# First stage of a one-core f32 network: modulation chunks in pairs around the first two FFN weight chunks

## The chip, the cores and the metric

One core of one Trainium2 chip runs the whole program. The metric is the device time of one execution in microseconds (us), lower is better. Engines are named as in the profile: PE is TensorE (PEld its weight loads), DVE VectorE, ACT ScalarE, SP SyncE, whose queue issues nearly all DMAs.

## What is computed

A network on 256 tokens of 1024 features: two layers of (FFN, token mixer, FFN), then two more mixers. Only the very first stage matters here, the modulation and the first half of the FFN of layer 0:

```python
mod = (jax.nn.silu(c) @ ada_w[l] + ada_b[l]).reshape(b_, N_SUB, 3, D_MODEL)
y = swiglu(modulate(x, mod[:, 0, 0], mod[:, 0, 1]), ffn_w13[l, 0], ffn_w2[l, 0])
# modulate(x, shift, scale) = x * (1 + scale) + shift
# swiglu(h, w13, w2): a, b = split(h @ w13); (silu(a) * b) @ w2
```

`shift` is a vector of 1024 values, the product of `silu(c)` with 1024 columns of `ada_w`, and `scale` is one more such vector. All is f32, and the products are wanted at nearly f32 accuracy.

## The kernel before, in words

**Layout.** Features lie on the partitions: the tokens `x` are 8 feature tiles (k or t = 0 to 7) of 128 x 256. All weights come from HBM as one stream of chunks of 1 MB (128 x 2048 f32), in the order of the list `order`, into a ring of RING = 8 places in SBUF. The list is written by the PE program as it is built: `take` enters a chunk that PE uses, `leave` one that another engine uses. SP issues the loads strictly in that order (L1424 to L1432); for chunk n it first waits until chunk n - 8, which had the same place, has been released (L1428). PE releases a weight chunk after its last product (L376), DVE an ada chunk after its second half has been read.

**Kinds of chunks.** An ada chunk holds 256 columns of `ada_w`, transposed. DVE multiplies each half with `silu(c)` and adds up along the row (`mod_half`, L2083 in the profile), so one chunk gives 2 feature tiles of one vector. Chunks 0 to 3 are the shift, 4 to 7 the scale (GATE = 8). A w13 chunk j holds 128 columns of the a half and 128 of the b half of `w13` for all 8 feature tiles; a w2 chunk holds 256 rows of `w2`.

**Products in halves.** For accuracy each operand is split into a rounded part (fp32r) and the rest. ACT makes the rounded part of a weight chunk (`whole`, L1479, tile whi_wk or whi_xa; four places, HALVES = 4), DVE the rest, over the chunk itself (`lows`, L2151, tile low). Tokens: `xhi` is the rounded modulated token, `xa` the unrounded one, `xlo` = xa - xhi. For each feature tile and each half of the columns PE makes three matmuls 128x128 by 128x256: whi x xhi, low x xhi, whi x xlo. So a w13 chunk is 8 x 2 x 3 = 48 matmuls, and a w2 chunk also 48.

**Order at the start.** SP: cond, ada chunks 0 and 1, cols (the biases), ada chunks 2 to 7, w13 0 (chunk 8, which waits for ada chunk 0), the tokens xt (L1437, after chunk 8), then w13 1, ada(1,0), w13 2, ada(0,8), w13 3, the table tab (L1439, after chunk 13), w2 0, ada(1,1), w13 4, w13 5, w2 1 and so on. ada(1,c) belongs to the next stage, ada(0,8) to the output gate of this one. DVE: all 8 ada chunks (after its definitions), then `modulation(0)` (aux = 1 + scale), then `modulate` (L2175): xhi of tiles 4 to 7, the low part of w13 0, xa of tiles 0 to 3, xlo of all tiles, the low parts of w13 1 and w13 2. ACT (`modulate`, L1517): whole(0) (w13 0), xhi of tiles 0 to 3, xa of tiles 4 to 7, whole(1), whole(2), whole(3). PE (`ffn`, L388): for w13 0 the products of tile after tile as xhi arrives, then the low ones, then those with xlo; from w13 1 on it waits for the low part of the whole chunk, and then runs its 48 matmuls without a wait.

**After that** ACT copies the tokens with a scale (ax), then per w13 chunk j computes the silu of the a half (`sil`), and runs `whole` for the chunk four further on. DVE per w13 chunk: silu times b (`hf`), rounded part and rest of h (`h`), then `lows` for the chunk three further on, then up to one or two ada chunks (`mod_part`). The program order is fixed on each engine: whoever waits holds back all that is behind it. What stands behind whole(3) on ACT is ax, sil(0), and so everything that DVE does from hf(0) on, the low part of w13 3 included:

```python
for c, (kind, j) in enumerate(FFN_ORDER):      # DVE, ffn: w13 0, w13 1, w13 2, w13 3, w2 0, ...
    if kind == "w13":
        eng.wait_ge(scalar_done, step("sil", m, j))
        ...
    if c + 3 < len(FFN_ORDER):
        lows(m, c + 3)
```

Of the kernel before, what the change touches and what calls it, by code (L numbers as in the profile page):

```python
# [90 lines left out]
def build(nc, stream, cond_in, cols_in, tab_in, wg_in, xt_in, ct_in, out, spread, marks):  # L91
# [3 lines left out]
    with ExitStack() as ctx:  # L95
# [52 lines left out]
        def step(*key):  # L148

            return marks[key][1] if marks else 1  # L150
# [21 lines left out]
        def bank(b, lo=0, hi=512):  # L172
            return PS[:, b, lo:hi]
# [16 lines left out]
        def tiles(ap, n):  # L190
            return ap.rearrange("p (t n) -> p t n", n=n)
# [149 lines left out]
        def _(eng):  # L341
# [41 lines left out]
            def leave(*tag):  # L383

                found[("chunk_no",) + tag] = ("", len(order))
                order.append(tag)

            def ffn(l, f):  # L388
# [3 lines left out]
                def take_halves(*tag):  # L392
# [4 lines left out]
                        eng.wait_ge(vector_done, step("low", m, c))  # L397
                    return whi(m, c), tiles(low[:, n % RING, :], 256)

                for p in range(12):  # L400
                    if p < FT // 2:
                        for j in (2 * p, 2 * p + 1):
                            hi, lo = take_halves("w13", l, f, j)
                            b = 4 + j % 3
                            if j >= 3:
                                eng.wait_ge(vector_done, step("h", m, j - 3))
                            if j == 0:
                                for k in range(KT):
                                    eng.wait_ge(*step_of("xh", m, k))
                                    for half in range(2):  # L410
                                        mm(bank(b, 256 * half, 256 * half + 256), hi[:, k, P * half:P * half + P], xhi[:, k, :], k == 0 and half == 0, False, free=True)
                                eng.wait_ge(vector_done, step("low", m, 0))
                                for k in range(KT):
                                    for half in range(2):
                                        mm(bank(b, 256 * half, 256 * half + 256), lo[:, k, P * half:P * half + P], xhi[:, k, :], False, False, free=True)
                                for k in range(KT):
                                    eng.wait_ge(vector_done, step("xl", m, k))
                                    for half in range(2):
                                        mm(bank(b, 256 * half, 256 * half + 256), hi[:, k, P * half:P * half + P], xlo[:, k, :], False, k == KT - 1, free=True)
                            else:  # L420
                                for half in range(2):
                                    o, at = bank(b, 256 * half, 256 * half + 256), slice(P * half, P * half + P)
                                    for k in range(KT):
                                        if m == 3 and j == 1 and half == 0 and k == 4:
                                            eng.wait_ge(vector_done, step("low2", m, 1))
                                        mm(o, hi[:, k, at], xhi[:, k, :], k == 0, False)
                                        mm(o, lo[:, k, at], xhi[:, k, :], False, False)
                                        mm(o, hi[:, k, at], xlo[:, k, :], False, k == KT - 1)
                            release()
                            found["ab", m, j] = found["chunk", held[0]]  # L430
                            c += 1
                            if j % 2 == 0 and late_ada(m, p):
                                leave("ada", m, late_ada(m, p))
# [968 lines left out]
                last[0].then_inc(tensor_done, 1)  # L1402
                done.named("fsum")

            for ch in range(GATE):
                leave("ada", 0, ch)
            for l in range(DEPTH):
                ffn(l, 0)
                norm_sums(3 * l)
# [8 lines left out]
        @block.sync  # L1418
        def _(eng):
            eng.dma_start(cond[:, :], cond_in[0:1, 0:D].partition_broadcast(P)).then_inc(cond_landed, 16)  # L1420
            mid = found["chunk_no", "w13", 1, 1, 4][1]
            wg_after = found["chunk_no", "gla_in", 0][1]
            rows = 0
            for n, tag in enumerate(order):  # L1424
                if tag == ("rounded",):
                    continue
                if n >= RING:
                    eng.wait_ge(*step_of("chunk", n - RING))  # L1428
                if tag[0] == "cond2":
                    eng.dma_start(ring[:, n % RING, :], cond_in[0:1, D:3 * D].partition_broadcast(P)).then_inc(landed[n % RING], 16)  # L1430
                    continue
                eng.dma_start(ring[:, n % RING, :], stream[rows if marks else 0]).then_inc(landed[n % RING], 16)  # L1432
                rows += 1
                if n == 1:
                    eng.dma_start(cols[:, :], cols_in).then_inc(params_in, 16)
                if n == GATE:
                    eng.dma_start(res[:, :, XS], xt_in.rearrange("(k p) t -> p k t", p=P)).then_inc(tokens_in, 16)  # L1437
                if n == GATE + 5:
                    eng.dma_start(tab[:, :], tab_in).then_inc(tables_in, 16)  # L1439
                if n == wg_after:  # L1440
                    eng.wait_ge(vector_done, step("q_read", MLA_H - 1))
                    eng.dma_start(wg, wg_in).then_inc(gates_in, 16)
                if n == mid:
                    eng.wait_ge(vector_done, step("oa_done", 4))
                    eng.wait_ge(vector_done, step("lh", 4, 2))
                    eng.dma_start(res[:, :, CS], ct_in.rearrange("(k p) t -> p k t", p=P)).then_inc(tokens_in, 16)
            for q in range(4):
                eng.wait_ge(vector_done, step("final", q))
                eng.dma_start(out.rearrange("(k p) t -> p k t", p=P)[:, 2 * q:2 * q + 2], tiles(ff_cen, 256)[:, 2 * q:2 * q + 2]).then_inc(out_stored, 16)
            eng.wait_ge(out_stored, 64)  # L1450
# [3 lines left out]
        def _(eng):  # L1454
# [24 lines left out]
            def whole(m, c):  # L1479

                n = of_ffn(m // 3, (m % 3) // 2, c)
                if c >= HALVES:
                    eng.wait_ge(*step_of("chunk", of_ffn(m // 3, (m % 3) // 2, c - HALVES)))
                elif m == 3:
                    eng.wait_ge(*step_of("chunk", of_ffn(0, 1, (29, 30, 31, 32)[c])))
                elif m:
                    eng.wait_ge(tensor_done, step("oa" if c < 3 else "acc", m - 1))
                eng.wait_ge(landed[n % RING], loads(n))
                act(whi(m, c), tiles(ring[:, n % RING, :], 256), ACT.Copy, "whole", m, c).then_inc(scalar_done, 1)
# [8 lines left out]
            def highs(m, i, scale, bias, kts):  # L1498

                for t in kts:  # L1500
                    act(xhi[:, t, :], i[:, t], ACT.Identity, "xh", m, t, scale=scale[:, t:t + 1], bias=bias[:, t:t + 1]).then_inc(scalar_done, 1)

            def tokens(m, i, scale, bias):

                for t in range(4, KT):
                    act(xa[:, t, XS], i[:, t], ACT.Identity, "xg", m, t, scale=scale[:, t:t + 1], bias=bias[:, t:t + 1]).then_inc(scalar_done, 1)
                found["xm_a", m] = found["xg", m, KT - 1]
# [9 lines left out]
            def modulate():  # L1517

                m, x = 0, aux[:, 0, :]
                whole(m, 0)  # L1520
                eng.wait_ge(tokens_in, 16)
                eng.wait_ge(vector_done, step("aux", m))
                highs(m, res[:, :, XS], x[:, 0:8], mod[:, 0, 0:8], range(4))
                tokens(m, res[:, :, XS], x[:, 0:8], mod[:, 0, 0:8])
                whole(m, 1)
                whole(m, 2)
                whole(m, 3)

# [530 lines left out]
        def _(eng):  # L2059
# [44 lines left out]
            def mod_part(m, ch):  # L2104

                for t in range(2):
                    mod_half(m, ch, t)
# [66 lines left out]

            def modulate():  # L2175

                m, x = 0, aux[:, 0, :]
                highs(m, res[:, :, XS], x[:, 0:8], mod[:, 0, 0:8])
                lows(m, 0)
                affine(xa[:, :, XS], res[:, :, XS], x[:, 0:8], mod[:, 0, 0:8], range(4))  # L2180
                low_tokens(m)
                lows(m, 1)
                lows(m, 2)

            def context(half):
# [640 lines left out]
                    tt(tiles(ff_cen, 256)[:, hs], tiles(ff_ax, 256)[:, hs], over(ff_rstd, 2), MUL, "final", q).then_inc(vector_done, 1)  # L2826

            eng.wait_ge(params_in, 16)
            for ch in range(GATE):
                mod_part(0, ch)  # L2830
            modulation(0)
            eng.wait_ge(tokens_in, 16)
            for l in range(DEPTH):
                ffn(l, 0)
# [186 lines left out]
```

## Time and profile before

| | us |
|---|---|
| median of three runs | 1774.16 (1772.45 to 1776.2) |
| the profiled execution, its own time | 1776.33 |
| its span in the trace | 1774.3 |
| PE busy | 1686.1 |
| DVE busy | 1323.5 |
| ACT busy | 777.0 |

The span is the time from the first to the last instruction in the trace of that one execution. Busy time counts overlapping pieces of an engine once. All matmuls are recorded under one helper line (L347), all ACT operations under L1459, and the DVE ones under L2068 (tensor_tensor), L2071 (tensor_scalar) and L2083 (the ada products), so they are told apart by their tiles.

### The profile page before, as it was taken

To read this page: it belongs to the slowest core of one execution; us is meant where nothing else is said; L and a number is where in the kernel's file an instruction comes from. 1 tells how busy PE (TensorE), PEld (TensorE's weight loads), DVE (VectorE), ACT (ScalarE), POOL (GpSimd) and SP (SyncE) were. 2 spreads that over 40 slices of the span, in tenths; PEclk is the share of its full clock that TensorE was granted. 3 is DMA by queue.
4 is the path that set the end of the run, shared out by engine and by line. 5 is a ranking of instruction groups with operands and counts; after the bars stand their busy time and mean duration, and the time that the engine had idled before them with its cause. 6 is when DMAs were issued, how large, how long until landed. Compare 5 with 4: busy or idle time off the path is not lost. (4 is left out here: it accounts for less than half of the span.)

```text
span 1774.3 us, 30736 instructions
## 1 busy us (share of the span) xinstructions
PE 1686.1 (95%) x13112; PEld 1512.1 (85%) x13112; DVE 1323.5 (75%) x1965; ACT 777.0 (44%) x997; POOL 6.3 (0%) x14
## 2 busy tenths in 40 slices
PE   2999989999999999999899999999999999999998
PEld 2999978888899989999798779999886555759898
DVE  7777788855877778998878557999767768567844
ACT  2433365323633354343753327343652345355354
POOL 0000000000000000000000000000000000000000
PEclk9999999999999999999999999999999999999999
DMA  9868536351577746885364435776153200223102
GB/s 390 340 270 305 207 108 246 133 202 63 203 305 285 282 180 271 321 316 198 119 227 155 179 128 207 273 279 229 48 213 143 95 34 15 107 95 143 48 24 96
DMA packets 48807, 331.92 MB, mean 187 GB/s; under 512 B 5256, under 2 KB 8480, under 8 KB 9376
## 3 DMA queue, kind: packets, MB, share of 16 engines
q1 hardware_dynamic: 47808, 326.79, 48.2%
q0 software_dynamic: 864, 3.17, 0.7%
q8 instruction: 104, 1.70, 0.4%
q14 instruction: 31, 0.25, 0.0%
HBM read 328.87 MB, written 1.07 MB: 186 GB/s over the span
## 5 line engine op out<-in xcount | busy, mean ns | idle before, releaser
L347 PE MATMUL ps<-xhi,low 128*128 128x256 f32 x2048 | 499.5, 283 | 4.2 <-ACT xhi L1459 4.2
L347 PEld LDWEIGHTS ps<-xhi,low 128*128 128x128 f32 x2048 | 360.5, 190 | 6.4 <-ACT xhi L1459 5.6
L347 PE MATMUL ps<-xhi,whi_wk 128*128 128x256 f32 x1072 | 298.5, 288 | 40.5 <-ACT xhi L1459 38.7
L347 PE MATMUL ps<-xlo,whi_wk 128*128 128x256 f32 x1072 | 291.5, 281 | 0.0
L1459 ACT ACTIVATE wk<-ps 128x256 f32<-128x256 f32 (+5 forms) x219 | 108.1, 503 | 386.8 <-PE ps L347 320.8
L1459 ACT ACTIVATE whi_wk<-ring 128x2048 fp32r<-128x2048 f32 x100 | 191.6, 1918 | 195.3 <-DMA ring<-in_stream_dram 145.2
L347 PEld LDWEIGHTS ps<-xhi,whi_wk 128*128 128x128 f32 x1072 | 203.5, 195 | 43.2 <-issue 41.8
L2068 DVE TENSOR_TENSOR low<-ring,whi_wk 128x2048 fp32r<-128x2048 f32 (+1 forms) x101 | 228.4, 2264 | 6.6 <-ACT whi_wk L1459 6.6
L347 PE MATMUL ps<-wk 64*64 64x64 f32 (+10 forms) x2712 | 210.3, 262 | 5.8 <-ACT wk L1459 4.3
L347 PEld LDWEIGHTS ps<-wk 64*64 64x64 f32 (+4 forms) x2712 | 162.3, 146 | 55.0 <-issue 29.5
L347 PEld LDWEIGHTS ps<-xlo,whi_wk 128*128 128x128 f32 x1072 | 197.9, 189 | 0.0
L347 PE MATMUL ps<-hhi,low 128*128 128x256 f32 x704 | 196.8, 280 | 0.0
L2083 DVE CUSTOM_DVE_ANT_0 ring<-ring,cond,cols 128x1024 f32<-128x1024 f32 x144 | 178.3, 1278 | 11.0 <-DMA cols<-in_cols_dram 10.9
L1459 ACT ACTIVATE wk<-wk 128x256 f32<-128x256 f32 (+9 forms) x154 | 94.6, 643 | 200.9 <-DVE wk L2074 154.9
L347 PE MATMUL ps<-xa,ring 128*128 128x256 f32 (+1 forms) x608 | 146.0, 396 | 3.4 <-DVE xa L2071 3.1
L2068 DVE TENSOR_TENSOR wk<-wk,ps 128x256 f32<-128x256 f32 (+2 forms) x130 | 57.9, 462 | 122.1 <-ACT wk L1459 108.6
L347 PE MATMUL ps<-hhi,whi_wk 128*128 128x256 f32 x528 | 148.0, 280 | 0.0
L347 PE MATMUL ps<-hlo,whi_wk 128*128 128x256 f32 x528 | 147.9, 280 | 0.0
L347 PEld LDWEIGHTS ps<-xa,ring 128*128 128x128 f32 x608 | 114.3, 191 | 30.1 <-issue 11.5
L347 PEld LDWEIGHTS ps<-hhi,low 128*128 128x128 f32 x704 | 132.2, 188 | 0.0
L2068 DVE TENSOR_TENSOR low<-ring,low 128x2048 fp32r<-128x2048 f32 x41 | 93.2, 2286 | 48.4 <-ACT low L1459 48.2
L347 PE MATMUL ps<-wk,tab 128*128 128x256 f32 (+3 forms) x370 | 96.6, 422 | 22.8 <-ACT wk L1459 19.9
(141 smaller groups left out, 2861.7 us busy)
## 6 DMA issues: line engine op xcount, KB each, us to landing
ring<-in_stream_dram SPq DMA_DIRECT2D x302, 1024.0 KB, 5.7
ring<-in_cond_dram SPq DMA_DIRECT2D x4, 1024.0 KB, 4.6
wk<-spread_dram POOLq DMA_DIRECT2D x4, 384.0 KB, 5.1
wk<-spread_dram POOLq DMA_DIRECT2D x2, 768.0 KB, 6.9
tab<-in_tab_dram SPq DMA_DIRECT2D x1, 1440.0 KB, 20.5
res<-in_xt_dram SPq DMA_DIRECT2D x1, 1024.0 KB, 17.5
res<-in_ct_dram SPq DMA_DIRECT2D x1, 1024.0 KB, 9.9
out_dram<-wk SPq DMA_DIRECT2D x4, 256.0 KB, 2.4
```

Source lines behind the costliest of these rows:

```text
L347: last[0] = nc.tensor.matmul(o, l, r, start=start, stop=stop, skip_group_check=free)
L1459: return nc.scalar.activation(o, i, f, **kw)
L2068: return do(v.tensor_tensor(o, a, b, op), *key)
L2083: return do(v.tensor_tensor_reduce(o, w, c, 1.0, bias, MUL, ADD, total), *key)
```

## The change

The 8 ada chunks of the first stage are taken in four pairs (p, p + 4), each of which gives shift and scale of two feature tiles. The stream becomes: ada 0, 4, 1, 5, w13 0, ada 2, 6, w13 1, ada 3, 7, and from chunk 10 on it is as before. cols is issued ahead of the stream, the tokens after chunk 1, tab after chunk 16. DVE makes aux for each pair; ACT makes xhi and xa of all 8 tiles; PE takes the products of w13 0 and w13 1 in the order of a hand-written list (`first_two`), and releases both chunks at the end of it. The number of matmuls is the same.

```diff
--- before.py
+++ after.py
@@ -397,8 +397,79 @@
                         eng.wait_ge(vector_done, step("low", m, c))
                     return whi(m, c), tiles(low[:, n % RING, :], 256)
 
+                def first_two():
+
+                    nos = []
+                    firsts = [True, True]
+
+                    def take_first(j, *before):
+
+                        for ch in before:
+                            leave("ada", 0, ch)
+                        take("w13", 0, 0, j)
+                        nos.append(held[0])
+
+                    def products(j, weights, tokens, k):
+
+                        for half in range(2):
+                            mm(bank(4 + j, 256 * half, 256 * half + 256), weights[:, k, P * half:P * half + P], tokens[:, k, :],
+                               firsts[j], tokens is xlo and k == KT - 1, free=True)
+                            firsts[j] = False
+
+                    def low_of(j):
+                        return tiles(low[:, nos[j] % RING, :], 256)
+
+                    take_first(0, 0, 4, 1, 5)
+                    eng.wait_ge(scalar_done, step("whole", 0, 0))
+                    for k in range(4):
+                        eng.wait_ge(scalar_done, step("xh", 0, k))
+                        products(0, whi(0, 0), xhi, k)
+                    eng.wait_ge(vector_done, step("low", 0, 0))
+                    for k in range(4):
+                        products(0, low_of(0), xhi, k)
+                    for k in (0, 1):
+                        eng.wait_ge(vector_done, step("xl", 0, k))
+                        products(0, whi(0, 0), xlo, k)
+                    take_first(1, 2, 6)
+                    for k in (4, 5):
+                        eng.wait_ge(scalar_done, step("xh", 0, k))
+                        products(0, whi(0, 0), xhi, k)
+                        products(0, low_of(0), xhi, k)
+                    for k in (2, 3):
+                        eng.wait_ge(vector_done, step("xl", 0, k))
+                        products(0, whi(0, 0), xlo, k)
+                    eng.wait_ge(scalar_done, step("whole", 0, 1))
+                    for k in range(6):
+                        products(1, whi(0, 1), xhi, k)
+                    for k in range(4):
+                        products(1, whi(0, 1), xlo, k)
+                    for ch in (3, 7):
+                        leave("ada", 0, ch)
+                    for k in (6, 7):
+                        eng.wait_ge(scalar_done, step("xh", 0, k))
+                        products(0, whi(0, 0), xhi, k)
+                        products(0, low_of(0), xhi, k)
+                        products(1, whi(0, 1), xhi, k)
+                    for k in (4, 5):
+                        eng.wait_ge(vector_done, step("xl", 0, k))
+                        products(0, whi(0, 0), xlo, k)
+                        products(1, whi(0, 1), xlo, k)
+                    eng.wait_ge(vector_done, step("low", 0, 1))
+                    for k in range(KT):
+                        products(1, low_of(1), xhi, k)
+                    for j in range(2):
+                        for k in (6, 7):
+                            eng.wait_ge(vector_done, step("xl", 0, k))
+                            products(j, whi(0, j), xlo, k)
+                        held[0] = nos[j]
+                        release()
+                        found["ab", 0, j] = found["chunk", held[0]]
+
                 for p in range(12):
-                    if p < FT // 2:
+                    if m == 0 and p == 0:
+                        first_two()
+                        c = 2
+                    elif p < FT // 2:
                         for j in (2 * p, 2 * p + 1):
                             hi, lo = take_halves("w13", l, f, j)
                             b = 4 + j % 3
@@ -1402,8 +1473,6 @@
                 last[0].then_inc(tensor_done, 1)
                 done.named("fsum")
 
-            for ch in range(GATE):
-                leave("ada", 0, ch)
             for l in range(DEPTH):
                 ffn(l, 0)
                 norm_sums(3 * l)
@@ -1418,6 +1487,7 @@
         @block.sync
         def _(eng):
             eng.dma_start(cond[:, :], cond_in[0:1, 0:D].partition_broadcast(P)).then_inc(cond_landed, 16)
+            eng.dma_start(cols[:, :], cols_in).then_inc(params_in, 16)
             mid = found["chunk_no", "w13", 1, 1, 4][1]
             wg_after = found["chunk_no", "gla_in", 0][1]
             rows = 0
@@ -1432,10 +1502,8 @@
                 eng.dma_start(ring[:, n % RING, :], stream[rows if marks else 0]).then_inc(landed[n % RING], 16)
                 rows += 1
                 if n == 1:
-                    eng.dma_start(cols[:, :], cols_in).then_inc(params_in, 16)
-                if n == GATE:
                     eng.dma_start(res[:, :, XS], xt_in.rearrange("(k p) t -> p k t", p=P)).then_inc(tokens_in, 16)
-                if n == GATE + 5:
+                if n == 2 * GATE:
                     eng.dma_start(tab[:, :], tab_in).then_inc(tables_in, 16)
                 if n == wg_after:
                     eng.wait_ge(vector_done, step("q_read", MLA_H - 1))
@@ -1517,12 +1585,24 @@
             def modulate():
 
                 m, x = 0, aux[:, 0, :]
+
+                def pair(p, *keys):
+
+                    eng.wait_ge(vector_done, step("aux", m, p))
+                    for key in keys:
+                        for t in (2 * p, 2 * p + 1):
+                            o = xhi[:, t, :] if key == "xh" else xa[:, t, XS]
+                            act(o, res[:, t, XS], ACT.Identity, key, m, t, scale=x[:, t:t + 1], bias=mod[:, 0, t:t + 1]).then_inc(scalar_done, 1)
+
+                eng.wait_ge(tokens_in, 16)
+                pair(0, "xh", "xg")
                 whole(m, 0)
-                eng.wait_ge(tokens_in, 16)
-                eng.wait_ge(vector_done, step("aux", m))
-                highs(m, res[:, :, XS], x[:, 0:8], mod[:, 0, 0:8], range(4))
-                tokens(m, res[:, :, XS], x[:, 0:8], mod[:, 0, 0:8])
+                pair(1, "xh", "xg")
+                pair(2, "xh")
                 whole(m, 1)
+                pair(2, "xg")
+                pair(3, "xh", "xg")
+                found["xm_a", m] = found["xg", m, KT - 1]
                 whole(m, 2)
                 whole(m, 3)
 
@@ -2174,12 +2254,31 @@
 
             def modulate():
 
-                m, x = 0, aux[:, 0, :]
-                highs(m, res[:, :, XS], x[:, 0:8], mod[:, 0, 0:8])
+                m, o, x = 0, mod[:, 0, :], aux[:, 0, :]
+
+                def pair(p):
+
+                    mod_part(m, p)
+                    mod_part(m, p + 4)
+                    eng.wait_ge(vector_done, done.count)
+                    ts(x[:, 2 * p:2 * p + 2], o[:, 8 + 2 * p:10 + 2 * p], 1.0, ADD, None, None, "aux", m, p).then_inc(vector_done, 1)
+
+                def low_pair(p):
+
+                    for t in (2 * p, 2 * p + 1):
+                        eng.wait_ge(scalar_done, step("xg", m, t))
+                        tt(xlo[:, t, :], xa[:, t, XS], xhi[:, t, :].bitcast(F32), SUB, "xl", m, t).then_inc(vector_done, 1)
+
+                pair(0)
+                low_pair(0)
                 lows(m, 0)
-                affine(xa[:, :, XS], res[:, :, XS], x[:, 0:8], mod[:, 0, 0:8], range(4))
-                low_tokens(m)
+                pair(1)
+                pair(2)
+                low_pair(1)
+                pair(3)
+                low_pair(2)
                 lows(m, 1)
+                low_pair(3)
                 lows(m, 2)
 
             def context(half):
@@ -2826,9 +2925,6 @@
                     tt(tiles(ff_cen, 256)[:, hs], tiles(ff_ax, 256)[:, hs], over(ff_rstd, 2), MUL, "final", q).then_inc(vector_done, 1)
 
             eng.wait_ge(params_in, 16)
-            for ch in range(GATE):
-                mod_part(0, ch)
-            modulation(0)
             eng.wait_ge(tokens_in, 16)
             for l in range(DEPTH):
                 ffn(l, 0)
```

## Rows read from the trace of the kernel before

**Rows 1.** Page: busy us (share of the span) and instructions.
```profile
PE 1686.1 (95%) x13112; PEld 1512.1 (85%) x13112; DVE 1323.5 (75%) x1965; ACT 777.0 (44%) x997; POOL 6.3 (0%) x14
```
**Rows 2.** Who waited for whom, PE, 42 to 227 us: total, times, longest us.
```profile
PE ps L347 <- DVE wk L2068: 1.1, 1, 1.1
```
**Rows 3.** Timeline, PE: start, us, operation, count, idle before.
```profile
32.13 3.73 PE L347 MATMUL ps<-xhi,whi_wk 128*128 128x256 f32 x16 [32.13 <-ACT xhi L1459]
35.70 2.04 PE L347 MATMUL ps<-xhi,low 128*128 128x256 f32 x16
...
41.54 0.35 PE L347 MATMUL ps<-xhi,whi_wk 128*128 128x256 f32 x1 [1.79 <-DVE low L2068]
...
42.91 0.41 PE L347 MATMUL ps<-xhi,whi_wk 128*128 128x256 f32 x1
...
45.47 0.41 PE L347 MATMUL ps<-xhi,whi_wk 128*128 128x256 f32 x1
...
54.46 0.28 PE L347 MATMUL ps<-xhi,whi_xa 128*128 128x256 f32 x1
```
**Rows 4.** Tile hhi, 50 to 66 us: ns min/median/max, first and last start.
```profile
L347 PE MATMUL ps<-hhi,whi_wk x16: 277/279/285, 60.1 to 65.4; 128*128 128x256 f32 x16
```
**Rows 5.** Timeline, DVE, the ada products and what follows.
```profile
10.94 1.28 DVE L2083 CUSTOM_DVE_ANT_0 ring<-ring,cond,cols 128x1024 f32<-128x1024 f32 x1 [10.94 <-DMA cols<-in_cols_dram]
...
30.25 0.08 DVE L2083 DVE_READ_ACCUMULATOR2_ANT mod<- 128x1 f32 x1
30.36 0.17 DVE L2071 TENSOR_SCALAR aux<-mod 128x8 f32<-128x8 f32 x1
...
32.68 2.29 DVE L2068 TENSOR_TENSOR low<-ring,whi_wk 128x2048 fp32r<-128x2048 f32 x1
...
36.42 2.77 DVE L2068 TENSOR_TENSOR xlo<-xa,xhi 128x256 fp32r<-128x256 f32 x8
...
49.21 2.29 DVE L2068 TENSOR_TENSOR low<-ring,whi_xa 128x2048 fp32r<-128x2048 f32 x1
```
**Rows 6.** Timeline, ACT.
```profile
28.47 1.91 ACT L1459 ACTIVATE whi_wk<-ring 128x2048 fp32r<-128x2048 f32 x1 [22.38 <-DMA ring<-in_stream_dram]
31.39 2.08 ACT L1459 ACTIVATE xhi<-res,mod,aux 128x256 fp32r<-128x256 f32 x4 [1.00 <-DMA res<-in_xt_dram]
...
43.92 1.91 ACT L1459 ACTIVATE whi_xa<-ring 128x2048 fp32r<-128x2048 f32 x1 [3.16 <-DMA ring<-in_stream_dram]
```
**Rows 7.** DMA issues of short windows around 2.75, 13.5 and 13.84 us: count, KB, us to landing.
```profile
ring<-in_stream_dram SPq DMA_DIRECT2D x1, 1024.0 KB, 10.7
...
ring<-in_stream_dram SPq DMA_DIRECT2D x1, 1024.0 KB, 14.9
...
res<-in_xt_dram SPq DMA_DIRECT2D x1, 1024.0 KB, 17.5
```
**Rows 8.** Timeline, SP's queue: issue start, us, count.
```profile
2.75 11.05 SPq L1432 DMA_DIRECT2D ring<-in_stream_dram  x7
...
13.84 0.44 SPq L1437 DMA_DIRECT2D res<-in_xt_dram  x1
...
39.78 0.33 SPq L1432 DMA_DIRECT2D ring<-in_stream_dram  x1
...
59.27 0.80 SPq L1432 DMA_DIRECT2D ring<-in_stream_dram  x2
```
**Rows 9.** Landing of those two issues at 59.27 us, the first alone, then both.
```profile
ring<-in_stream_dram SPq DMA_DIRECT2D x1, 1024.0 KB, 4.7
...
ring<-in_stream_dram SPq DMA_DIRECT2D x2, 1024.0 KB, 6.5
```
**Rows 10.** Windows: length, busy (count) of PE, granted clock, DMA share, GB/s.
```profile
32.00:35.30 3.30, 3.17 (x14) 1.00 1.01 422
...
42.60:45.30 2.70, 2.70 (x15) 0.50 1.04 437
```
**Rows 11.** PE groups of the window 32 to 35.3 us: busy, mean ns.
```profile
L347 PE MATMUL ps<-xhi,whi_wk 128*128 128x256 f32 x14 | 3.5, 434 | 32.1 <-ACT xhi L1459 32.1
```

## The prediction

> **What bounds the kernel now.** PE is busy 95% of the span [rows 1], so the start, where it is not, comes first. The list of waits shows that between 42 and 227 us, which is the first FFN nearly to its end, PE waited 1.1 us in all [rows 2]. So from 42 us on a delay of PE is a delay of the kernel, and a gain is a gain, and only what happens before matters. The timeline of PE shows the start: nothing until 32.1, the products of w13 0 until its release lets SP issue at 39.78 [rows 8], 1.8 us of idleness, then w13 1, w13 2 and, at 54.46, the first product of w13 3 (the first with whi_xa) [rows 3]. That start at 54.46 is the mark against which I sum. Full speed is read between it and the first product of w2 0 at 60.1 [rows 4]: 5.64 us for 48 matmuls, 0.1175 us each. At half clock twelve matmuls lie between the starts at 42.91 and 45.47 [rows 3], 0.213 us each, and the granted clock there reads 0.50 [rows 10].
>
> Why does PE start at 32.1? DVE reads the first ada chunk at 10.94 and the eighth ends at 30.33, 19.4 us without a pause, 2.42 us a chunk [rows 5]. The w13 0 chunk and the tokens land at 28.4 and 31.3: issued at 13.47 (the last of the seven issues that end at 13.80) and 13.84, landing 14.9 and 17.5 us later [rows 7, 8]. So DVE and the transfers run in step, and the idea to have products before both are through is sound.
>
> **What the change does at the front.** Transfers first. Chunk 2 lands at 2.75 + 10.7 = 13.45 and chunk 8 at 28.4, so a chunk takes 2.49 us, and the tokens behind it 3.0 [rows 7, 8]. In the new stream w13 0 has four chunks fewer ahead of it and the tokens more: 28.4 - 4 x 2.49 + 3.0 = 21.4. cols, issued first, lets DVE start before 10.94; it costs nothing, for the same bytes stand ahead of w13 0. Ada 4 is in at 13.45 - 2.49 = 11.0, and the tokens, in the place of chunk 2, at 13.45 + 0.5 = 13.95.
>
> DVE is the trap. After the first pair (11.0 + 2.42 + 0.27 = 13.7) its program has the first two xlo and then lows(0), which waits for whole(0), which waits for w13 0. ACT needs 1.91 us for it [rows 6]: 21.4 + 1.95 = 23.3. Ada 1 and ada 5 are in by about 19, but stand behind this wait. DVE idles from about 16.5 (tokens 13.95, four ACT operations 2.08 [rows 6], one xlo) to 23.3 and has six ada chunks left where it had finished all eight at 30.33. From there every step is a row [rows 5]: low of w13 0 takes 2.29, a pair 4.85 with 0.27 for aux, an xlo pair 0.7 (2.77 for eight). So low 0 ends at 25.6, aux 1 at 30.7, aux 2 at 35.8, xlo 2 and 3 at 36.5, aux 3 at 41.6, xlo 4 and 5 at 42.3, low 1 at 44.6, xlo 6 and 7 at 45.3. DVE is rid of 8 tensor_scalars and ACT gets them, at 0.52 each [rows 6]; on ACT they lie in idle time and cost nothing, except that whole(1) starts after xhi 4 and 5, at 36.9, and ends at 38.8, whole(2) at 45.6 and low 2 at 47.9. The cover for these is ACT's wait for the pairs; were it gone, they would cost 8 x 0.52 = 4.2 us.
>
> PE: early bursts of w13 0 fit between these times. From 38.8 it has left 20 matmuls of w13 1 with tiles 0 to 5, then 12 with xhi 6 and 7 (42.2 and 42.7), 8 with xlo 4 and 5, 16 with low 1 (from 44.6), and 4 of w13 0 with xlo 6 and 7, after which w13 0 is released. At full clock this is waiting most of the time and ends at 44.6 + 20 x 0.1175 = 47.0. The clock is not likely to be full. The first 14 matmuls of before took 434 ns on average against 277 to 285 at full speed [rows 11, 4], 0.227 us apart, though the clock column shows 1.00 [rows 10]: PE had been idle for 32 us. One more half stretch, around 42.6 to 45.3 [rows 10], followed an idle time of 1.8 us [rows 3]. One such stretch of 3.4 us (42.3 to 45.7) from 38.8 on gives 47.5, one from 42.2 on gives 48.4, and half clock all the way 38.9 + 60 x 0.213 = 51.7. I take one stretch, 48.0. w13 1 is released 4 matmuls later, 48.5. Before it was 54.46 - 5.64 = 48.8. So the work of PE on the first two chunks is through at about the time of before: eight microseconds of earlier start have been spent in the waits.
>
> **What the change does behind it.** The ring decides. A release of w13 0 lets chunk n + 8 be issued. Before, w13 0 was chunk 8 and stood in front of chunk 16 (w13 4), issued at 39.78 [rows 8]. Now it is chunk 4 and stands in front of chunk 12 (ada(0,8)), and behind that in SP's queue stand w13 3, w2 0, ada(1,1), w13 4 and tab. Before, w13 3 was already on its way at 39 and in at 43.9 [rows 6]. Now it can't be issued before 48.0. The queue will be empty by then (chunk 11 lands at about 38.8), so the nearest row is the pair of issues at 59.27, also on an idle queue: 4.7 us to land for the first, 59.27 + 0.47 + 6.5 = 66.2 for the second, 6.9 after the first issue [rows 8, 9]. ada(0,8) is the first, w13 3 the second: 48.0 + 0.1 + 6.9 = 55.0.
>
> ACT sits in whole(3) until then, and ax and sil(0) are queued behind it, and DVE's hf(0), h(0) and low 3 behind those. Before, whole(3) started at 43.92 [rows 6], low 3 at 49.21 and ended at 51.50 [rows 5]; with 0.12 until PE's next matmul (41.54 against the end of low 1 at 41.4) this chain is 7.7 us, and nothing in it changes. It hid behind w13 1 and w13 2; now it is bare. w13 3 starts at 55.0 + 7.7 = 62.7. w13 2 is done at 48.5 + 5.64 = 54.1, so PE idles 8.6 us. That is 62.7 - 54.46 = +8.2 us. After so long an idle time the first 3.4 us run at half clock, as from 32.1 on, which loses 1.7. The sum is **+9.9 us**. Before had the half stretch of 42.3 to 45.7 too, but it is inside the mark of 54.46.
>
> Is it given back later? Counted on from low 3 (62.6) with the same rows, low 4 ends at 66.0, low 5 at 71.9 and low 6 at 77.8, while PE wants them at 70.0, 75.6 and 81.3, so DVE isn't late again. SP issues w2 1 when DVE has read ada(1,0) at 68.4, and w13 4 and tab long before. tab is wanted only after the FFN. As PE was not waiting in before (1.1 us), there is nothing from which to win it back.
>
> Bounds: all waits, no half clock, gives a release at 47.0, w13 3 at 61.7 and +7.2. Half clock all the way gives 66.4, +11.9, and with the restart 13.6 to 15.3 (one or two stretches). One page speaks about the transfers: the Trainium skill, DMA: Bandwidth & Descriptors, Specifications, puts what one core gets from HBM at about 358 GB/s. The row reads 422 [rows 10] and disagrees; by 358 a chunk would take 2.9 us, and w13 3 would come 0.4 later.
>
> The profiled execution took 1776.33 for a span of 1774.3; the median is 2.2 lower. +9.9 on the profiled execution is 1786.2, and on the median of 1774.16, which I forecast, **1784.1**. Run to run the kernel varies by about 2 us, so 0.2% (3.5 us) is what a measurement can tell from no change.
>
> **Rivals.** (1) *PE stays at half clock in the bursts.* The early products are separated by waits of 2 to 7 us. For it: the 434 ns of the first matmuls and the fall after 1.8 us of idleness. Against: before, full speed came back in the middle of short groups, the 16 low ones from 35.70 on took 2.04 us with the last one's whole length [rows 3]. The release is then at 51.7, and the total +13.6 to +15.3, 1787.8 to 1789.5. The Trainium skill says it as a rule (TensorE: Matmul & The Clock Gate, HAM oscillation): groups of matmuls separated by waits each start slow again. The trace agrees for the two places that it has. Chance 0.14. (2) *Faster.* If w13 0 were released early enough, w13 3 would be in time, and w13 2 would end at 54.1 or, without a half stretch, 53.1: -0.4 to -1.4 us, 1773. The place is SP's wait before chunk 12, and the point from which it decides is a release at 54.46 - 14.7 = 39.8. It would take DVE 8 us less than its rows say, so it must rest on an order other than the one I read. A gain of over 3.5 us would need PE through both chunks by 45, ahead of xlo 6 and 7. Chance 0.03. (3) *Absorbed.* The stall is there, but later stages have slack that swallows it, so that 0 to +3.5 is left, 1774 to 1777.7. For it: from 227 us on other engines end waits of PE. Against: those waits follow PE's own results and move with it. 0.07. (4) *Half the size.* Transfers or ACT are quicker than the rows, say w13 3 in at 52: +3.6 to +7, 1779.5 as its middle. 0.06.
>
> **How the numbers follow.** The forecast (a release at 47 to 49, one restart) has 0.70. The range goes from +7.2 less 2 us of run-to-run difference, 1779.5, to +15.3, 1789.5. It holds the forecast, the clock rival and half of case 4. Slower takes all but (2) and (3): 0.90; same 0.07; faster 0.03.
>
> **What would show it.** Timeline of DVE: idle from about 16.5 to 23.3, released by whole(0); aux 3 near 41.6. Timeline of SP: an issue at about 48, with a wait released by PE, after a pause of some 17 us since chunk 11; DMA share near 0 between 39 and 48. ACT: a wait for a DMA of about 9 us ahead of whi_xa near 55. PE: first matmul near 23.3, bursts, w13 2 done near 54, 8.6 us of idleness, w13 3 at 62.7 with matmuls of over 400 ns at first, and no wait of note from there to the end of the FFN. I am wrong if SP issues chunk 12 before 42, if w13 3 starts before 58, or if it does start at 62.7 and the total is nevertheless within 3.5 us.

## The result, and the profile after

The changed kernel is slower: 1786.05 us (1784.69 to 1787.7) against 1774.59 for the kernel before, ratio 1.0062, interval 1.005 to 1.0074. The profiled execution took 1786.51 with a span of 1784.7, 10.4 more than before.

The timeline of PE shows where. Its columns are start, us, operation, count, idle before.

```profile
23.65 1.19 PE L347 MATMUL ps<-xhi,whi_wk 128*128 128x256 f32 x4 [23.65 <-ACT whi_wk L1527]
31.59 1.29 PE L347 MATMUL ps<-xhi,whi_wk 128*128 128x256 f32 x4 [6.75 <-ACT xhi L1527]
32.68 1.91 PE L347 MATMUL ps<-xhi,low 128*128 128x256 f32 x8
34.38 1.05 PE L347 MATMUL ps<-xlo,whi_wk 128*128 128x256 f32 x4
...
38.96 1.70 PE L347 MATMUL ps<-xhi,whi_wk 128*128 128x256 f32 x12 [0.56 <-ACT whi_wk L1527]
40.49 1.12 PE L347 MATMUL ps<-xlo,whi_wk 128*128 128x256 f32 x8
...
46.65 1.12 PE L347 MATMUL ps<-xlo,whi_wk 128*128 128x256 f32 x8
48.05 0.36 PE L347 MATMUL ps<-xhi,whi_wk 128*128 128x256 f32 x1 [0.29 <-DVE low L2148]
...
63.80 0.55 PE L347 MATMUL ps<-xhi,whi_xa 128*128 128x256 f32 x1 [9.85 <-DVE low L2148]
```

PE starts at 23.65 instead of 32.13 [rows 3], and yet w13 2 starts at 48.05, only 0.8 earlier than the 48.8 of before (54.46 less 5.64). w13 3, which followed at 54.46 before [rows 3], now follows at 63.80 after 9.85 us of waiting. The first product of w2 0 is at 72.3 instead of 60.1 [rows 4], 12.2 later (tile hhi, first and last start):

```profile
L347 PE MATMUL ps<-hhi,whi_wk x16: 277/279/282, 72.3 to 77.6; 128*128 128x256 f32 x16
```

The waiting is named as one for DVE's low, but DVE had been waiting as well. One has to follow it back. The timelines of DVE and ACT:

```profile
45.62 2.29 DVE L2148 TENSOR_TENSOR low<-ring,whi_wk 128x2048 fp32r<-128x2048 f32 x1 [0.43 <-ACT whi_wk L1527]
60.29 0.42 DVE L2148 TENSOR_TENSOR wk<-wk,ps 128x256 f32<-128x256 f32 x1 [12.38 <-ACT wk L1527]
...
61.41 2.28 DVE L2148 TENSOR_TENSOR low<-ring,whi_xa 128x2048 fp32r<-128x2048 f32 x1
```
```profile
43.67 1.91 ACT L1527 ACTIVATE whi_wk<-ring 128x2048 fp32r<-128x2048 f32 x1
56.13 1.91 ACT L1527 ACTIVATE whi_xa<-ring 128x2048 fp32r<-128x2048 f32 x1 [10.55 <-DMA ring<-in_stream_dram]
58.07 1.91 ACT L1527 ACTIVATE wk<-res 128x2048 f32<-128x2048 f32 x1
59.89 0.36 ACT L1527 ACTIVATE wk<-ps 128x256 f32<-128x256 f32 x1
```

DVE waits for the silu, which stands on ACT behind ax and whole(3), and whole(3) waits 10.55 us for the w13 3 chunk. The waits of SP's queue from 28 to 48 us (total, times, longest), its timeline, and the landing of its issues at 47.3, the first alone and then both:

```profile
SPq L1502 <- PE ps L347: 16.2, 1, 16.2
```
```profile
47.32 0.80 SPq L1502 DMA_DIRECT2D ring<-in_stream_dram  x2
```
```profile
ring<-in_stream_dram SPq DMA_DIRECT2D x1, 1024.0 KB, 4.8
...
ring<-in_stream_dram SPq DMA_DIRECT2D x2, 1024.0 KB, 6.6
```

SP stood 16.2 us before chunk 12, until PE released w13 0, and issued it at 47.32 and w13 3 behind it. 6.6 is the median of two, so the second took 2 x 6.6 - 4.8 = 8.4, and it landed at 56.1. The windows show the transfers idle before the release (39 to 47 us) and the clock of PE after the wait (length, busy and count of PE, PEld, DVE, ACT, POOL, granted clock, DMA share, GB/s):

```profile
39.00:47.00 8.00, 7.27 (x59) 7.06 (x60) 7.54 (x13) 4.78 (x7) 0.00 (x0) 1.00 0.00 0
54.00:63.70 9.70, 0.00 (x0) 0.00 (x0) 3.34 (x4) 6.20 (x6) 0.00 (x0) 0.62 1.02 433
63.70:70.00 6.30, 6.20 (x29) 6.23 (x30) 6.02 (x9) 2.58 (x3) 0.00 (x0) 0.50 0.56 232
70.00:76.00 6.00, 6.00 (x53) 6.00 (x53) 5.83 (x9) 3.42 (x3) 0.00 (x0) 1.00 0.91 336
```

Of the 12.2 us, 9.3 are the late start of w13 3. The other 2.9 are the half clock in which some 30 of its 48 matmuls ran (29 are recorded between 63.7 and 70 us): the 48 took 72.3 - 63.8 = 8.5 us instead of 5.64. After that PE waits 1.1 us until 240, as before [rows 2]:

```profile
PE ps L347 <- DVE wk L2148: 1.1, 1, 1.1
```

### The profile page after: what moved, and what is told of

Read it like the earlier page. It is cut to its first block and busy times, and to the rows that moved or that the text cites. A ratio compares the mean times of both kernels' runs of the same rounds, so it can differ in the third digit from the quotient of the medians.

```text
span 1784.7 us, 30737 instructions
## 1 busy us (share of the span) xinstructions
PE 1688.8 (95%) x13112; PEld 1515.1 (85%) x13112; DVE 1321.4 (74%) x1960; ACT 781.2 (44%) x1005; POOL 6.3 (0%) x14
## 5 line engine op out<-in xcount | busy, mean ns | idle before, releaser
L347 PEld LDWEIGHTS ps<-xa,ring 128*128 128x128 f32 x608 | 114.2, 191 | 30.1 <-issue 11.5
L347 PE MATMUL ps<-whi_xa,low 128*128 128x256 f32 (+1 forms) x552 | 116.3, 334 | 1.7 <-ACT whi_xa L1527 1.7
## 6 DMA issues: line engine op xcount, KB each, us to landing
res<-in_xt_dram SPq DMA_DIRECT2D x1, 1024.0 KB, 11.5
```

Source lines behind the costliest of these rows:

```text
L347: last[0] = nc.tensor.matmul(o, l, r, start=start, stop=stop, skip_group_check=free)
```

## The experiments

Three things can be at fault: SP's queue behind chunk 12, DVE's order, which makes the release of w13 0 late, and PE's idle times with their clock. All ratios are against the kernel before, run beside them on the same chip: 1777.23 us for the token wait, the stream order, the added wait and the filler, 1775.6 for the four others. The changed kernel itself was run once more beside those four only. The ratios are as recorded; the quotients of the medians given here differ from them by up to 0.0007, so the ratios with their intervals are what is compared.

**The changed kernel once more.** No edit.

> The changed kernel itself once more, so that the three others have it beside them: 0.5 to 0.7% slower than the kernel before.

1787.15 us, ratio 1.0063 (1.0049 to 1.0076). w2 0 starts at 71.7, with less half clock than in the first profile.

**The token wait of DVE.** The trace after shows what I had not read in the code. DVE waits for the tokens before anything else, so its first ada product is at 14.27. The prediction's first aux at 13.7 needs a start near 9.

```profile
14.27 1.28 DVE L2163 CUSTOM_DVE_ANT_0 ring<-ring,cond,cols 128x1024 f32<-128x1024 f32 x1 [14.27 <-DMA res<-in_xt_dram]
```
```diff
 eng.wait_ge(params_in, 16)
-eng.wait_ge(tokens_in, 16)
 ...
 pair(0)
+eng.wait_ge(tokens_in, 16)
 low_pair(0)
```

> The changed kernel, but DVE waits for the tokens only before its first xlo and no longer before its first ada product. Theory (hidden behind the wait for whole(0)): DVE starts near 9 us instead of 14.3, the first aux is there near 13.7 instead of 19.4, low of w13 0 still starts at 23.6, and nothing after it moves: within 0.5 us of the changed kernel, 1786. Rival (the 5 us late start of DVE runs through): 3 to 5 us faster, 1781 to 1783.

1789.38, ratio 1.0064 (1.0049 to 1.0079), against 1.0062 and 1.0063 of the changed kernel. The time itself is 3.4 us above the 1786 expected, but so is the kernel before beside it, by 2.6. The rival's 3 us less would be a ratio of 1.0045, outside the interval. The timeline of DVE shows its start 5.7 us earlier, and the low part of w13 0 only 0.2 earlier (23.38 instead of 23.58), so that the time has moved from one wait into the next:

```profile
8.58 1.28 DVE L2163 CUSTOM_DVE_ANT_0 ring<-ring,cond,cols 128x1024 f32<-128x1024 f32 x1 [8.58 <-DMA ring<-in_stream_dram]
...
23.38 2.29 DVE L2148 TENSOR_TENSOR low<-ring,whi_wk 128x2048 fp32r<-128x2048 f32 x1 [6.82 <-ACT whi_wk L1527]
```

The start of low 0 is set by w13 0, and the early wait is free as long as it is.

**DVE's order as well.** The token wait is moved as in the run above, and the low part of w13 0 goes behind the second pair:

```diff
 low_pair(0)
-lows(m, 0)
 pair(1)
+lows(m, 0)
 pair(2)
```

> The changed kernel, with DVE's token wait behind its first pair and the low part of w13 0 after the second pair instead of before it; the ring and SP as in the changed kernel. Theory (two costs in a row: DVE's order sets the release of w13 0, and the ring adds 16.5 us from there to w13 3): DVE goes on with ada 1 and 5 while w13 0 is under way, aux of the last pair is there at 36.7 instead of 41.6, w13 0 is released near 42 instead of 47.3, w13 3 starts near 58.7 instead of 63.8, with the same idle time and half clock before it: 5 us less than the changed kernel, still 5 to 7 more than before. Rival (the release is set by something else, transfers or ACT): release after 45, gain under 2 us.

1783.07, ratio 1.0038 (1.0025 to 1.0051). The release, seen as SP's issue of chunk 12, came at 42.63 instead of 47.32, and w13 3 at 59.08 instead of 63.80:

```profile
42.63 2.04 SPq L1502 DMA_DIRECT2D ring<-in_stream_dram  x4
```
```profile
59.08 0.55 PE L347 MATMUL ps<-xhi,whi_xa 128*128 128x256 f32 x1 [9.58 <-DVE low L2148]
```

The distance from release to w13 3 is the same in both, 16.45 and 16.48 us, and PE's wait nearly so, 9.58 and 9.85. DVE's order moves the release and w13 3 by 4.7 us, and the median by 4.1 (1787.15 to 1783.07); the ring adds its share whatever DVE does. The kernel stays 7.5 us above the one before, a little over the 5 to 7 expected.

**w13 2 and w13 3 ahead of the ada chunks in the stream.** The edit moves the entries of the two ada chunks in PE's program; the stream that it makes:

```diff
-10 ada(1,0)  11 w13 2  12 ada(0,8)  13 w13 3   14 w2 0
+10 w13 2     11 w13 3  12 ada(1,0)  13 ada(0,8) 14 w2 0
```

> The changed kernel with w13 2 and w13 3 as chunks 10 and 11, ahead of ada(1,0) and ada(0,8), all else the same. Ring theory (the loss is w13 3 queued behind chunk 12, which waits for the release of w13 0): w13 3 is issued near 31 us instead of 47 and is in by 42; w13 2 still runs from about 48 to 53.7, and w13 3 follows at once at 53.7 instead of 63.8, with no half clock there. w2 0 is now chunk 14 behind the release at 47 and lands near 56.5, so that its low part is about 1.4 us late, and w13 5 maybe 0.5: in all 0 to +2.5 against the kernel before, 1774.6 to 1777, which is 9 to 11 less than the changed kernel. Rival (the bursts of PE, the DVE order or more work on ACT cost the time, and the ring only passes it on): w13 3 still starts after 60 and the total stays above 1783.

1785.91, ratio 1.0043 (1.0029 to 1.0057). The step was right and the total was not: w13 3 followed w13 2 without a wait, but the wait turned up one chunk later, three times as long as I had expected (4.67 us against 1.4). w2 0 was now the third chunk issued at the release; it landed at 58.5, its silu and low followed late, and PE waited:

```profile
58.55 1.91 ACT L1530 ACTIVATE whi_wk<-ring 128x2048 fp32r<-128x2048 f32 x1 [8.93 <-DMA ring<-in_stream_dram]
```
```profile
64.28 0.55 PE L347 MATMUL ps<-hhi,whi_wk 128*128 128x256 f32 x1 [4.67 <-issue]
```

Two things were wrong in my sum for the front. w2 0 landed 2 us later than the 56.5 I had put. And sil(1) stands on ACT behind whole(4), so h(1) and low 4 on DVE came one after the other (60.76 to 64.1) instead of h(1) early. With the half clock after the wait, the first product of the second w2 chunk, the one with whi_xa, starts at 82.8 us, 5.7 later than the 77.1 of before; in the changed kernel it is 89.3, 12.2 later. So the new order moves the wait by one chunk and halves the delay in the front, but doesn't remove it. The total of 8.7 us more than before (1785.91 against 1777.23) is thus not the front alone. In the profiled execution 3 us more are lost near 400 us, where PE is busy throughout at half clock, in a place where before and the changed kernel read 1.00:

```profile
395.00:402.20 7.20, 7.20 (x36) 0.53 0.01 2
```

What makes the clock fall there is open.

**SP's turns alone.** The ring places and all other engines are as in the changed kernel.

```diff
-for n, tag in enumerate(order):
+turns = list(range(len(order)))
+turns[12:18] = [13, 14, 16, 17, 12, 15]
+for n in turns:
+    tag, rows = order[n], row_of[n]
 ...
```

(`row_of[n]` is the row of chunk n in HBM, as before. tab follows chunk 15.)

> The changed kernel, with SP alone changed: it issues chunks 13, 14, 16, 17 (w13 3, w2 0, w13 4, w13 5), whose places are free early, ahead of 12 and 15 (ada(0,8), ada(1,1)), whose places wait for PE's release of w13 0 and w13 1. Places, order of the work on PE, DVE and ACT as in the changed kernel. Theory (all of the loss is the head of SP's queue): w13 3 is in near 41.5 and w2 0 near 44, w13 2 runs from 48.05 to 53.7, w13 3 and w2 0 follow without a wait, and the first FFN is 0.5 to 1 us ahead of the kernel before; the total within 2 us of the kernel before, ratio 0.999 to 1.001. Rival (part of it is PE's bursts, the clock or ACT's load): ratio above 1.002.

1777.21 against 1775.6, ratio 1.0002 (0.9991 to 1.0013). The loss is gone, as far as this interval can tell (some 2 us either way). Between 43 and 227 us PE waits 0.3 us for low 2 and 0.3 for xhi besides the 1.1 of before, none of it for w13 3, and w2 0 starts at 59.7, 0.4 ahead of the kernel before:

```profile
PE ps L347 <- DVE wk L2153: 1.1, 1, 1.1
PE ps L347 <- DVE low L2153: 0.3, 1, 0.3
PE ps L347 <- ACT xhi L1532: 0.3, 1, 0.3
```
```profile
L347 PE MATMUL ps<-hhi,whi_wk x16: 277/279/282, 59.7 to 65.0; 128*128 128x256 f32 x16
```

**The same loss made in the kernel before.** One wait is added, nothing else.

```diff
 if n >= RING:
     eng.wait_ge(*step_of("chunk", n - RING))
+if n == 13:
+    eng.wait_ge(*step_of("chunk", 9))
```

> The kernel before with one added wait: SP issues chunk 13 (w13 3) only when w13 1 is released, near 49 us. Everything else, with ada chunks first and PE in the old order, as before. Ring theory: w13 3 lands 4.7 to 7 us after that, 53.7 to 56, starts 7.7 later at 61.4 to 63.7 instead of 54.5, and PE starts it at half clock: 9 to 12 us slower than before, 1783.5 to 1786.5, much like the whole change. Rival (a late w13 3 can be caught up by ACT and DVE, which have spare time, so the change's loss lies elsewhere): less than 4 us slower, under 1778.6.

1785.82, ratio 1.0041 (1.0026 to 1.0056). w13 3 starts at 60.06 after 6.98 us of waiting; w13 1 had been released at 47.5, earlier than the 49 on which I had worked it out, so that both w13 3 and the total (8.6 us more) came out a little under what was expected. The added wait holds back what stands behind w13 3 in the queue too, but up to the first product of w2 0, at 67.4, PE's only wait is the one for the low part of w13 3:

```profile
60.06 0.55 PE L347 MATMUL ps<-xhi,whi_xa 128*128 128x256 f32 x1 [6.98 <-DVE low L2070]
```

So a late w13 3, in a kernel with none of the change's other parts, costs most of what the change costs: ratio 1.0041 against 1.0062.

**Filler in PE's idle time.** 80 matmuls whose result nobody reads, in the changed kernel.

```diff
+if m == 0 and j == 3:
+    for i in range(80):
+        mm(bank(7, 0, 256), xlo[:, i % KT, 0:P], xhi[:, i % KT, :], True, True, free=True)
 hi, lo = take_halves("w13", l, f, j)
```

> The changed kernel with 80 added matmuls without use (128x128 by 128x256, into a bank that nobody reads) between w13 2 and w13 3, in the time in which PE otherwise stands idle; 80 x 0.1175 = 9.4 us of the 10.1. Theory (about 3 of the 12 us are the half clock after the idle time): w13 3 starts at 63.8 as in the changed kernel, but its 48 matmuls take 5.6 us instead of 8.5, and the total is 2.5 to 3 less, 1783. Rival (the slow start is not from the idle time, or is made up for later anyway): within 0.7 of the changed kernel, or slower.

1788.5, ratio 1.0056 (1.0041 to 1.0072). In the trace the effect is there: w13 3 started at 63.67 and ran at full clock (285 ns mean, in the PE groups of 63 to 69 us, where the changed kernel has 406 to 428), and w2 0 started at 69.4 instead of 72.3.

```profile
L348 PE MATMUL ps<-xhi,whi_xa 128*128 128x256 f32 x15 | 4.3, 285 | 0.1
```

In the total it doesn't show: the expected 1783 was missed, and the interval overlaps that of the changed kernel, as the rival has it. The four executions went from 1784.56 to 1790.22 us, in the order of their mean granted clock (0.988, 0.987, 0.986 and 0.985 for 1784.56, 1787.17, 1789.83 and 1790.22), so what the clock does later in the kernel differs by more than the effect sought. That the half clock costs 2.9 us where it stands is shown, that it costs this in the end is not.

**Both repairs**, SP's turns and DVE's order.

> Both repairs: SP's turns, and DVE's order with the low part of w13 0 after the second pair and the token wait behind the first. Theory: w13 2 starts when its low part is there, near 43.3 instead of 48.8 in the kernel before, w13 3 at 48.9 or when its low part is there, and nothing waits after that: 5 us faster than before, ratio 0.997, up to 2 us less or more by where the half clock stretches fall. Rival (transfers that were hidden before are now late, or DVE is): PE waits again between 49 and 80 and the ratio is 0.999 or more.

1771.61 against 1775.6, ratio 0.9977 (0.9966 to 0.9987): 4.0 us faster than the kernel before and 15.5 faster than the changed one. w13 2 starts at 43.54 with no wait before it, nothing waits between there and 227 except the 1.4 and 1.1 us that the list shows, and w2 0 starts 5.3 us before the kernel before:

```profile
43.54 0.36 PE L347 MATMUL ps<-xhi,whi_wk 128*128 128x256 f32 x1
```
```profile
PE ps L347 <- ACT wk L1532: 1.4, 1, 1.4
PE ps L347 <- DVE wk L2153: 1.1, 1, 1.1
```
```profile
L347 PE MATMUL ps<-hhi,whi_wk x20: 277/283/284, 54.8 to 89.8; 128*128 128x256 f32 x20
```

## Why the prediction came out as it did

**The mechanism was right in the main**: an earlier start spent in waits, PE through the first two chunks at about the old time, chunk 12 at the head of SP's queue, w13 3 late behind it, and nothing won back within the FFN. Taking away that one head of the queue takes the loss away, and putting a late w13 3 into the kernel before makes most of it. The forecast of 1784.1 was 2 us low (1786.05), +9.9 against +11.5. Two terms of the sum were too small, and a misread start of DVE cost nothing; the steps follow.

**Landing and DVE chain.** w13 0 was due at 21.4 and landed at 21.62, and whole(0) started at 21.64. aux 1, 2 and 3 were due at 30.7, 35.8 and 41.6; they ended at 30.9, 36.0 and 41.7. Read from rows, they held within 0.2 us.

**What I misread there.** The start of DVE near 9 and its idle time of 16.5 to 23.3. The sum has no wait for the tokens ahead of the first ada product, but the code has one; DVE's idle time was at the front, with 1.7 and 1.6 us later. That the later steps held all the same is because w13 0 comes after both, as the run without this wait shows: there DVE idles 6.8 us until 23.38, as the prediction has it, and the ratio doesn't move.

**Release of w13 0.** 48.0 with one stretch of half clock; measured 47.3, near the lower bound of 47.0. PE was at half clock in a place where it didn't matter: eight matmuls from 32.68 to 34.38 are 0.213 apart, though the clock column reads 1.00 there; from 38.96 to 40.49 twelve are 0.128 apart, near full rate. So rival 1, half clock in all bursts to the end, did not come. Of its waits of 2 to 7 us only one came, the 6.75 before 31.59; after that PE waited 1.31, 0.56 and 0.73 us, and ran at full rate or near it after each. The rule that the prediction cites there (the Trainium skill, TensorE: Matmul & The Clock Gate, HAM oscillation) agrees with the trace at the wait of 9.85 us, after which the matmuls started slow, and at those of 6.98 and 4.67 in the runs above. The wait of 6.75 us can't decide, as the four matmuls ahead of it were slow already (449 ns mean).

**From release to w13 3: the step that was mis-sized.** I had 14.7, it was 16.5. I read the 6.5 us of [rows 9] as the landing of the second chunk. It is the median of both, and the second took 2 x 6.5 - 4.7 = 8.3. In the changed kernel, where five chunks go out at the release, it was 8.4. All of the difference of 1.8 is in this landing (56.13 - 47.32 = 8.8 instead of 7.0); the chain behind it took 63.80 - 56.13 = 7.7, as forecast. The 1.8 makes up for the earlier release and more: 63.8 instead of 62.7.

**The restart.** 1.7 for half clock, from the stretch of 3.4 us before; it was 2.9, as the half clock lasted until about 70, 6 us into w13 3. This size is not fixed: in the repeat it was 2.3 (71.7 - 63.8 = 7.9 us for the 48 matmuls), in the run with the added wait 1.7 (67.4 - 60.06 = 7.3). The sum, 9.9 less 0.7 for the release, plus 1.8 and 1.2, thus stood at 12.2 when w2 0 started.

**At the end** the span was 10.4 longer and the median 11.5 (1786.05 against the 1774.59 beside it). That 12.2 became 10.4 is not explained by an experiment. In the repeat 11.6 at w2 0 became 8.2 in the span. Set side by side matmul by matmul, the delay is still 12.2 (11.6 in the repeat) at 230 us of before, and 10.3 (9.3) at 889 us. It isn't a late start being caught up: with SP's turns nothing was late at 230 us (-0.4), and by 889 us that kernel too stood 2.2 us lower, at -2.6. Nor can later half clock explain it alone: from 230 us on the clock stands at 0.50 for 34.1 us in all in the trace of before and for as long in the repeat, for 37.5 in the first profile of the changed kernel. So nothing here speaks for slack that swallows the stall. The total of this execution came 1.8 us nearer to the forecast by something that the prediction doesn't contain, which is luck, and what it is stays open.

## What to carry to other kernels

In a ring that is loaded in order, the chunk that is released late blocks the load that takes its place, and all that stands behind that load in the queue. Ask for every reordering which load is the first to need a place that a late release gives, and what else stands behind it in the queue. Work that is placed early on an engine only gains if it is also finished early: here PE started 8.5 us sooner and w13 2 only 0.8 sooner, as the last pair of tiles had its xhi at 42.8 where all eight were there at 33.5 before. And a wait in a fixed program order is read with all that stands behind it; issuing the loads whose places are free first, and keeping DVE on chunks that have landed, turned 0.6% slower into 0.2% faster.

## What the runs showed of the hardware that was not expected

Of two 1 MB chunks issued 0.4 us apart on an idle queue the first lands 4.7 to 4.8 us after its issue; the second took 8.4 at 47.7 (8.4 in the repeat too, 8.3 in the kernel before at 59.7) and, in the same execution, 6.8 at 70.0. So the second lands 4.0 us after the first in the one place and 2.5 in the other, and its landing is no fixed price. While the queue is kept full a further chunk takes 2.5. And the column of the granted clock can read 1.00 where matmuls run at half rate: in the changed kernel they were 0.213 us apart from 32.7 to 35.4, as in the stretches that read 0.50 [rows 3, 10]. After the wait of 9.85 us the half clock lasted 6 us of dense work, after the start at 32.1 in the kernel before some 3.4. And the filler shows that work without use in the wait keeps the clock: 80 matmuls there, and w13 3 started at full clock.
